# The later conditioning projection leaves the gate tiles and goes to attention branch B, with unsplit weights as the stationary operand

## The chip, the cores and the metric

The kernel runs on one core of one Trainium2 chip. The metric is the device time of one execution, in microseconds (us). Names of engines: PE is the TensorE's multiplication, PEld its weight load (every matmul in the trace has one of each), DVE is VectorE, ACT is ScalarE, POOL is GpSimd, SP is SyncE, which issues nearly all DMAs here.

## What is computed

One inference step of one layer for 1024 prompt tokens and 64 sample tokens (1088 columns, with a conditioning vector for each of the two). Everything is float32. Cut to what matters:

```
mod = silu(c) @ w_ada + b_ada               # w_ada is 1024 x 6144; two rows c: prompt, sample
sh1, sc1, gt1, sh2, sc2, gt2 = split(mod, 6)
h = rms_norm(x, g_norm1) * (1 + sc1) + sh1
z = h @ w_in                                 # q, k, v, index, gate_a, gate_b: 32 tiles of 128 columns
y_a = sparse top-256 attention (8 heads);  y_b = window attention with sinks (8 heads)
merged = sigmoid(gate_a) * (y_a @ w_oa) + sigmoid(gate_b) * (y_b @ w_ob)
x = x + gt1 * (merged @ w_out)
h2 = rms_norm(x, g_norm2) * (1 + sc2) + sh2
x = x + gt2 * (relu(h2 @ w_up)^2 @ w_down);  y = rms_norm(x, g_final)
```

The first third of `mod` (sh1, sc1) is needed before anything else. The other four parts (gt1, sh2, sc2, gt2: 4096 columns of w_ada, 16 MB) are first needed when `merged @ w_out` is added to x. They are what the change is about.

## The kernel before

The engines run programs of their own and meet at counting semaphores; each engine's order is the order of the code. There is no scheduler.

Dense products. Each float32 operand is split into a rounded part (`_hi`) and a rest (`_lo`), and a product is three matmuls in the one-pass format: hi.hi, lo.hi, hi.lo (L806, in `group_product`). A tile of 128 output columns is 8 k-steps x 3 products x 3 groups of 364 or 362 tokens: 72 matmuls. POOL splits each weight tile (L725, L727), two tiles ahead at most.

The 32 tiles of z come in four stretches. The last two lie beside the search for the 256th largest score: 32 rounds of bisection, in which DVE counts five blocks (L1656), and ACT the other two (L1301, `count_signs`), twice in each tile that it evacuates. 20 rounds lie in the ten tiles ahead of the gate tiles, the last 12 in the first six of the sixteen gate tiles (`T_GATE`). After the search DVE makes the selection masks.

The later part of `mod`, before: it is computed in the gate tiles. Its 4 MB per 1024 columns are loaded in 32 pieces of 512 KB (`load_ada_part`), POOL splits each (L752, L754, `split_ada`), and PE runs per piece 4 matmuls of 512 columns with the split silu(c) as stationary operand, 4 columns wide (L984, `ada_part`), after the first and the third token group of each gate tile. After every four pieces ACT copies the 4 x 512 result out (L1365) and PE turns and sums it with 4 small float32 matmuls against a 4 x 2 matrix (L993, `turn_ada`). At the end DVE adds the bias and makes `gain2` (L1542, L1549).

Then come transposes of the key cache and of token rows (L894, L1024), and the attention: 52 units of branch A, then 36 units of branch B (four pairs of heads, each with 8 query blocks and one sample unit). NA is the number of the first B unit. A B unit of two heads is, on PE: transposes of its probabilities (L1093, 4), the logits of the unit three ahead (L1065, L1066, 4 of 256 columns), the weighting of the values of the unit one behind (L1102 in `weigh_all`, 4 products of 64 columns in plain float32, which stand as 8 matmuls in the trace), and in the three units after a sample unit transposes of outputs (L1113). All the while DVE adds the biases and takes maxima, ACT takes exponentials. The queries of a head come by SP into one buffer `q_raw` (`load_q`), are rounded by ACT and split by POOL (L767); PE's logits of a new pair wait for it.

After B come the mix with the gates, the output projection and the two layers of the MLP, all L806.

Of the kernel before, what the change touches and what calls it, by code (L numbers as in the profile page):

```python
# [5 lines left out]
F32 = mybir.dt.float32  # L6

F32R = mybir.dt.float32r
# [5 lines left out]
P = 128  # L14
# [124 lines left out]
def hybrid_step(nc, x_prompt, x_sample, cache_k_a, cache_v_a, cache_kidx, cache_k_win, cache_v_win,  # L139
# [4 lines left out]
    with ExitStack() as ctx:  # L144
# [46 lines left out]
        silu_hl = keep("silu_hl", [P, KT, 4], F32R)  # L191
        pair_sum = keep("pair_sum", [4, 2])
# [30 lines left out]
        ada_raw = [at(f"ada_raw{s}", [P, 1024], F32, C + SEL_W + 1024 * s) for s in range(2)]  # L223
        ada_hi = at("ada_hi", [P, 1024], F32R, B + 14976)
        ada_lo = at("ada_lo", [P, 1024], F32R, B + 16000)
        ada_row = at("ada_row", [4, 512], F32, B + 9088)
# [68 lines left out]
        biasB = at("biasB", [P, 8, 2 * P], F32, C + SEL_W)  # L295
        biasBS = at("biasBS", [P, 4, 3 * CHUNK], F32, A)
# [145 lines left out]
        NGATE = NTILE - T_GATE  # L442
        NADA = 2 * NGATE

# [17 lines left out]
        def _(sp):  # L462
# [10 lines left out]
            for half in range(2):  # L473
                sp.dma_start(pair_sum[2 * half:2 * half + 2, :], ident_in[0:2, 0:2]).then_inc(sem("pair_sum_in"), 16)
# [59 lines left out]
            def load_ada_part(j):  # L534

                if j >= 2:
                    sp.wait_ge(sem("ada_split"), j - 1)
                i, kk = divmod(j, 4)
                sp.dma_start(ada_raw[j % 2][:, :].rearrange("p (k n) -> p k n", k=2),
                             bass.AP(w_ada.tensor, 2 * kk * P * 6 * DM + 2 * DM + 512 * i,  # L540
                                     [[6 * DM, P], [P * 6 * DM, 2], [1, 512]])).then_inc(sem(f"ada_raw_in{j % 2}"), 16)

# [33 lines left out]
            load_tile(T_GATE, 0)  # L576
            for q in range(NGATE):
                load_ada_part(2 * q)
                if q + 1 < NGATE:
                    load_tile(T_GATE + q + 1, (q + 1) % 2)  # L580
                if q == 12:
                    sp.wait_ge(sem("signs_counted"), SEL_BITS)
                    for half in range(2):
                        sp.dma_start(cacheA[:, :, half, :], cache_k_a[0, 0].rearrange("(t p) d -> p t d", p=P))\
                            .then_inc(sem("cacheA_in"), 16)
                load_ada_part(2 * q + 1)
            sp.wait_ge(sem("ada_split"), NADA)
# [66 lines left out]
            for hh in range(10, 16):  # L654
                load_q(hh)


# [11 lines left out]
            for g, _ in units[NA - 1]["turn"]:  # L669
                sp.wait_ge(sem(f"turned{g % 2}"), g // 2 + 1)  # L670
            load_mix_w(0, 0)
            load_mix_w(0, 1)
# [40 lines left out]
        def _(pl):  # L713
# [33 lines left out]
            def split_ada(j):  # L747

                pl.wait_ge(sem(f"ada_raw_in{j % 2}"), 16 * (j // 2 + 1))
                if j:  # L750
                    pl.wait_ge(sem("ada_job_done"), j)
                pl.tensor_copy(ada_hi[:, :], ada_raw[j % 2][:, :]).then_inc(sem("ada_hi_made"), 1)  # L752
                pl.wait_ge(sem("ada_hi_made"), j + 1)
                pl.tensor_tensor(ada_lo[:, :], ada_raw[j % 2][:, :], ada_hi[:, :].bitcast(F32),  # L754
                                 ALU.subtract).then_inc(sem("ada_split"), 1)

            split(0)
            for q in range(NGATE):
                split_ada(2 * q)
                if q + 1 < NGATE:  # L760
                    split((q + 1) % 2)
                split_ada(2 * q + 1)
# [29 lines left out]
        def _(pe):  # L792
# [25 lines left out]
            def project(trips, after=None):  # L818
                with loop(pe, trips, dict(per)) as i:
                    for u in range(2):  # L820
                        start_job()
                        for g, (c0, n) in enumerate(GROUPS):
                            pe.wait_ge(sem("h_lo_done"), -(-(c0 + n) // P))
                            group_product(u, KT, range(KT), slice(0, P), h_hi, h_lo, range(KT), c0, n, 3 * u + g, first=(g == 0))
                        if after:
                            after(i, u)
# [71 lines left out]
            def project_tile(u, between=None):  # L898

                start_job()  # L900
                for g, (c0, n) in enumerate(GROUPS):
                    pe.wait_ge(sem("h_lo_done"), -(-(c0 + n) // P))
                    group_product(u, KT, range(KT), slice(0, P), h_hi, h_lo, range(KT), c0, n, 3 * u + g, first=(g == 0))
                    if between:
                        between(g)
# [70 lines left out]
            def ada_part(j):  # L976

                i, kk = divmod(j, 4)
                pe.wait_ge(sem("ada_split"), j + 1)
                if kk == 0 and i:  # L980
                    pe.wait_ge(sem("ada_copied"), i)
                for k in range(2):
                    for p, w in enumerate((ada_hi, ada_lo)):
                        ins = pe.matmul(bank(6, 512, slice(0, 4)), silu_hl[:, 2 * kk + k, :], w[:, 512 * k:512 * k + 512],  # L984
                                        start=(kk == 0 and k == 0 and p == 0), stop=(kk == 3 and k == 1 and p == 1))
                ins.then_inc(sem("ada_job_done"), 1)

            def turn_ada(i):

                pe.wait_ge(sem("ada_copied"), i + 1)  # L990
                for t in range(4):
                    c = 8 * i + 2 * t
                    ins = pe.matmul(bank(7)[:, c:c + 2], ada_row[:, t * P:t * P + P], pair_sum[:, :], start=True, stop=True)  # L993
                ins.then_inc(sem("mod_turned"), 1)

            def beside_gate(q, g):

                if g == 0:
                    ada_part(2 * q)
                elif g == 2:  # L1000
                    ada_part(2 * q + 1)
                elif q and q % 2 == 0:
                    turn_ada(q // 2 - 1)

            pe.wait_ge(sem("pair_sum_in"), 32)
            for q in range(NGATE):
# [219 lines left out]
        def _(ac):  # L1226
# [134 lines left out]
            def ada_copy(i):  # L1361

                ac.wait_ge(sem("ada_job_done"), 4 * i + 4)
                ac.wait_ge(sem("mod_turned"), i + 1)
                ac.activation(ada_row[:, :], bank(6, 512, slice(0, 4)), ACT.Copy).then_inc(sem("ada_copied"), 1)  # L1365

            for q in range(NGATE):
                if q and q % 2 == 0:
                    ada_copy(q // 2 - 1)
                z_tile(q % 2, (zs.n + q - q % 2) * 8 + 16, bass.AP(zT, (T_GATE + q) * P * TOK, [[TOK, P], [1, TOK]]), q < 6)  # L1370
            ada_copy(7)


# [138 lines left out]
        def _(dv):  # L1512
# [13 lines left out]
            dv.wait_ge(sem("silu_done"), 1)  # L1526
            by_k = siluT[:, :].rearrange("p (s k) -> p k s", s=2)
            link(dv.tensor_copy(silu_hl[:, :, 0:2], by_k))
            link(dv.tensor_tensor(silu_hl[:, :, 2:4], by_k, silu_hl[:, :, 0:2].bitcast(F32), ALU.subtract))
# [9 lines left out]
            def mod_out(c0, n, b):  # L1539

                for s in range(2):
                    ins = dv.tensor_tensor(modT[:, c0:c0 + n, s], bank(b, 2 * n).rearrange("p (m s) -> p m s", s=2)[:, :, s],  # L1542
                                           vecT[:, c0:c0 + n], ALU.add)
                    link(ins)
# [23 lines left out]
            mod_out(0, 16, 6)  # L1568
# [152 lines left out]

            dv.wait_ge(sem("mod_turned"), 9)
            mod_out(16, 32, 7)
            gain(gain2, 4, 56)
            dv.sem_inc(sem("mod_done"), 1)
# [139 lines left out]
            for part in range(3):  # L1865
                turn_lo(7, part)

# [138 lines left out]
```

## Time and profile before

| | |
|---|---|
| device time, 3 runs | 1994.02 us median (1990.91 to 1996.86) |
| the profiled execution: its device time, its span | 1993.32 us, 1991.1 us |
| PE busy | 1836.5 us, 92% |
| PE weight loads busy | 1739.3 us, 87% |
| DVE, ACT, POOL busy | 1013.1, 588.9, 596.1 us |
| mean granted PE clock | 0.943 of full |

Times in rows count from the start of the span. A busy PE is not PE at its peak: matmuls are pipelined, so the mean duration of one is longer than the distance between two. The granted clock, PEclk, is 1.00 for 2.4 GHz and 0.50 for 1.2 GHz; values between are means over a stretch that holds both.

### The profile page before, as it was taken

What the parts mean: (1) busy time and instruction counts of PE and PEld (TensorE: products, weight loads), DVE (VectorE), ACT (ScalarE), POOL (GpSimd) and SP (SyncE); (2) the same over time, 40 slices, a digit from 0 to 9 for tenths busy, and PEclk for the clock granted to TensorE, in tenths of its full rate; (3) what the DMA queues carried; (4) which work ended last, traced back from release to release, by engine and by line L of the source; (5) the groups of instructions that cost most, each with busy time, mean ns of one, the idle gap of its engine ahead of it and who ended that gap; (6) DMA issues with size and microseconds to landing.
All of it is one profiled execution on the core that took longest, in us unless ns stands there. A gap on an engine that the chain in (4) does not pass through costs nothing.

```text
span 1991.1 us, 29516 instructions
## 1 busy us (share of the span) xinstructions
PE 1836.5 (92%) x10885; PEld 1739.3 (87%) x10885; DVE 1013.1 (51%) x2230; ACT 588.9 (30%) x1121; POOL 596.1 (30%) x337
## 2 busy tenths in 40 slices
PE   7699999899897999877999969999999999999996
PEld 2498999788786888777999959999999999999996
DVE  1648888899604555666464343343434243433344
ACT  3345565441014444455331052020202020101112
POOL 0322224568851101112232223332222223222220
PEclk9699999999997899977799979999999999999998
DMA  7420233344535122211245101111111111111112
GB/s 273 120 59 22 68 98 129 121 148 140 139 129 138 45 66 66 58 35 44 90 133 172 44 11 43 43 42 43 52 42 42 42 42 42 42 51 44 42 42 90
DMA packets 154752, 153.91 MB, mean 77 GB/s; under 512 B 20248, under 2 KB 129128, under 8 KB 154120
## 3 DMA queue, kind: packets, MB, share of 16 engines
q1 hardware_dynamic: 150760, 137.76, 23.7%
q10 hardware_dynamic: 3920, 15.19, 1.9%
q8 instruction: 45, 0.74, 0.2%
q14 instruction: 27, 0.22, 0.0%
HBM read 127.80 MB, written 25.19 MB: 77 GB/s over the span
## 4 chain that ended last, share of the span: by engine, by line
PE 69%; DVE 15%; ACT 5%; issue 4%; POOL 3%; DMA 2%; DVEq 0%; SPq 0%; ACTq 0%; POOLq 0%
PE psum L806 51%; DVE count_dump L1656 6%; PE psum L1102 5%; PE psum L1093 2%; PE psum L933 2%; PE psum L966 2%; PE psum L1065 1%; PE psum L1066 1%; PE psum L847 1%; PE psum L984 1%; DVE u_lo L1954 1%; DVE h_f L1578 1%; POOL ada_lo L754 1%; PE psum L1069 1%; DVE cand L1664 1%
## 5 line engine op out<-in xcount | busy, mean ns | idle before, releaser
L806 PE MATMUL psum<-h_hi,w_hi 128*128 128x362 f32 (+1 forms) x1440 | 479.2, 333 | 17.6 <-POOL h_lo L784 10.7
L806 PE MATMUL psum<-h_lo,w_hi 128*128 128x362 f32 (+1 forms) x1440 | 476.3, 331 | 0.0
L806 PE MATMUL psum<-h_hi,w_lo 128*128 128x362 f32 (+1 forms) x1440 | 475.3, 330 | 0.0
L725 POOL CAST w_hi<-w_raw 128x1024 fp32r<-128x1024 f32 x112 | 124.3, 1110 | 906.1 <-PEq L810 694.8
L806 PEld LDWEIGHTS psum<-h_hi,w_hi 128*128 128x128 f32 x1440 | 273.6, 190 | 26.3 <-POOL h_lo L784 12.6
L727 POOL TENSOR_TENSOR w_lo<-w_raw,w_hi 128x1024 fp32r<-128x1024 f32 x112 | 277.6, 2479 | 9.0
L1904 DVE SCALAR_TENSOR_TENSOR xT<-psum,modT,xT 128x64 f32<-128x64 f32 (+7 forms) x288 | 136.2, 497 | 275.1 <-PE psum L806 275.1
L806 PEld LDWEIGHTS psum<-h_lo,w_hi 128*128 128x128 f32 x1440 | 274.0, 190 | 1.4
L806 PEld LDWEIGHTS psum<-h_hi,w_lo 128*128 128x128 f32 x1440 | 273.9, 190 | 0.0
L806 PE MATMUL psum<-u_hi,w_hi 128*128 128x362 f32 (+1 forms) x768 | 253.0, 329 | 2.7 <-DVE u_lo L1954 2.7
L806 PE MATMUL psum<-u_lo,w_hi 128*128 128x362 f32 (+1 forms) x768 | 252.1, 328 | 0.0
L806 PE MATMUL psum<-u_hi,w_lo 128*128 128x362 f32 (+1 forms) x768 | 251.5, 327 | 0.0
L1492 ACT ACTIVATE u_sq<-u_relu 128x362 f32<-128x362 f32 (+1 forms) x96 | 48.8, 508 | 624.0 <-DVE u_relu L1949 624.0
L1954 DVE TENSOR_TENSOR u_lo<-u_sq,u_hi 128x362 fp32r<-128x362 f32 (+1 forms) x96 | 114.4, 1192 | 107.0 <-ACT u_hi L1494 107.0
L806 PEld LDWEIGHTS psum<-u_hi,w_hi 128*128 128x128 f32 x768 | 144.2, 188 | 5.0 <-issue 5.0
L806 PEld LDWEIGHTS psum<-u_hi,w_lo 128*128 128x128 f32 x768 | 144.5, 188 | 0.0
L806 PEld LDWEIGHTS psum<-u_lo,w_hi 128*128 128x128 f32 x768 | 144.4, 188 | 0.0
L1656 DVE TENSOR_SCALAR_CACHE_REDUCE count_dump<-score,thresh 128x384 f32<-128x384 f32 (+4 forms) x160 | 130.6, 876 | 1.1
L767 POOL TENSOR_TENSOR q_hl<-q_raw,q_hl 64x1088 fp32r<-64x1088 f32 x16 | 39.9, 2494 | 299.7 <-ACT q_hl L1389 280.2
L1949 DVE TENSOR_SCALAR u_relu<-psum 128x362 f32<-128x362 f32 (+1 forms) x96 | 51.1, 532 | 143.0 <-PE psum L806 143.0
L1301 ACT ACTIVATE sign_dump<-score,thresh 128x1024 f32<-128x1024 f32 x64 | 102.2, 1600 | 46.5 <-DVE thresh L1652 46.5
L1283 ACT ACTIVATE z_out<-psum 128x362 f32<-128x362 f32 (+1 forms) x78 | 36.3, 468 | 174.1 <-PE psum L806 174.1
(291 smaller groups left out, 3079.2 us busy)
## 6 DMA issues: line engine op xcount, KB each, us to landing
w_raw<-in_w_in SPq DMA_DIRECT2D x32, 512.0 KB, 4.9
ada_raw<-in_w_ada SPq DMA_DIRECT2D x32, 512.0 KB, 3.9
w_raw<-in_w_up SPq DMA_DIRECT2D x32, 512.0 KB, 4.1
w_raw<-in_w_down SPq DMA_DIRECT2D x32, 512.0 KB, 3.5
zT_scratch<-z_out ACTq DMA_DIRECT2D x27, 544.0 KB, 2.7
q_raw<-zT_scratch SPq DMA_DIRECT2D x32, 272.0 KB, 4.3
gate<-zT_scratch SPq DMA_DIRECT2D x16, 544.0 KB, 4.5
ada_w<-in_w_ada SPq DMA_DIRECT2D x4, 2048.0 KB, 9.3
```

Source lines behind the costliest of these rows:

```text
L725: pl.tensor_copy(w_hi[slot][:, :], w_raw[slot][:, :]).then_inc(sem("w_hi_made"), 1)
L727: pl.tensor_tensor(w_lo[slot][:, :], w_raw[slot][:, :], w_hi[slot][:, :].bitcast(F32), ALU.subtract).then_inc(sem("w_split"), 1)
L767: pl.tensor_tensor(q[64:P, :], q_raw[64:P, ::-1], q[64:P, :].bitcast(F32), ALU.subtract)\
L806: ins = pe.matmul(bank(b, n), w[:, k, wc], x[:, a, c0:c0 + n], start=(m == 0 and p == 0), stop=(m == len(wk) - 1 and p == 2))
L933: ins = pe.matmul(bank(4 + g, m), w[slot][:, k * P:k * P + P], x[:, k, c0:c0 + m], start=(k == 0 and p == 0), stop=(k == KT - 1 and p == 2))
L1102: ins = pe.matmul(bank(6 + u["n"] % 2)[:, HD * lane:HD * lane + HD], probT[s][0:n, m * P:m * P + P], values(u, kb), start=(kb == 0), stop= ...
L1301: ins = ac.activation(sign_dump[g % 2][r, 0:c.stop - c.start], score[r, c], ACT.Sign, scale=-1.0, bias=thresh[r, g:g + 1].bitcast(F32), ac ...
L1492: ac.activation(u_sq[:, s, 0:n], u_relu[:, s, 0:n], ACT.Square).then_inc(sem("u_squared"), 1)
L1656: return dv.tensor_scalar(count_dump[r, c], score[r, c], th[r, g:g + 1].bitcast(F32), None, op, ALU.add, accum_out=count[r, g:g + 1])
L1904: ins = dv.scalar_tensor_tensor(x, ps if isinstance(m, int) else ps.unsqueeze(1), gt, x, ALU.mult, ALU.add)
L1949: dv.tensor_scalar(u_relu[:, s, 0:n], bank(3 * (d % 2) + g, n), 0.0, None, ALU.max)\
L1954: dv.tensor_tensor(u_lo[:, d, c0:c0 + n], u_sq[:, s, 0:n], u_hi[:, d, c0:c0 + n].bitcast(F32), ALU.subtract).then_inc(sem("u_done"), 1)
```

## The change

The gate tiles lose all that stood between their groups, and become eight trips of the plain loop that the other tiles use, on SP, POOL and PE; ACT's loop over them keeps the last 12 rounds of the search. The later part of `mod` is computed in branch B: 32 chunks of 128 columns, each loaded whole (512 KB in rows of 512 bytes) into one of three buffers `ada_c`, not split, and used as the stationary operand in plain float32, 128 x 128 for each of 8 k-steps, against the two columns of silu(c). The result has the columns of `mod` on the partitions, so nothing needs to be turned. Chunk j goes to unit NA + j, between the waits of `weigh_all` and its products. The core of the diff:

```
-            for q in range(NGATE):
-                project_tile(q % 2, between=lambda g, q=q: beside_gate(q, g))
-            turn_ada(7)
-            pe.wait_ge(sem("mod_done"), 2)
+            project(8)
...
+            def ada_chunk(j):
+                pe.wait_ge(sem(f"ada_c_in{j % 3}"), 16 * (j // 3 + 1))
+                for k in range(KT):
+                    ins = pe.matmul(ada_bank(j)[:, 256 + 2 * j:258 + 2 * j], ada_c[j % 3][:, k, :], siluT[:, k::KT],
+                                    start=(k == 0), stop=(k == KT - 1))
+                ins.then_inc(sem("ada_used"), 1)
...
                 if u["n"] >= 2:
                     pe.wait_ge(sem("y_done"), u["n"] - 1)
+                if 0 <= u["n"] - NA < NADA:
+                    ada_chunk(u["n"] - NA)
                 for k, (g, before, tiles) in enumerate(groups):
                     weigh(u, g, before, tiles)
...
-            split(0)
-            for q in range(NGATE):
-                split_ada(2 * q)
-                if q + 1 < NGATE:
-                    split((q + 1) % 2)
-                split_ada(2 * q + 1)
+            splits(8, 2)
...
+            def load_ada_chunk(j):
+                if j >= 3:
+                    sp.wait_ge(sem("ada_used"), 4 + j - 2)
+                sp.dma_start(ada_c[j % 3][:, :, :],
+                             bass.AP(w_ada.tensor, 2 * DM + P * j, [[6 * DM, P], [P * 6 * DM, KT], [1, P]]))\
+                    .then_inc(sem(f"ada_c_in{j % 3}"), 16)
...
-            for hh in range(10, 16):
-                load_q(hh)
+            load_q(10)
+            q_after = {4: 11, 8: 12, 13: 13, 17: 14, 22: 15}
+            for j in range(NADA):
+                load_ada_chunk(j)
+                if j == 5:
...
+                    load_mix_w(0, 0)
+                    load_mix_w(0, 1)
+                if j in q_after:
+                    load_q(q_after[j])
```

DVE's six small operations (bias, `gain2`) move from ahead of the cache transposes to the end of branch B. Two tiny loads (`pair_sum`) at the very start and two DVE operations on silu(c) go.

POOL, the first two gate tiles, before: weight tiles (`w_raw`) and pieces of w_ada (`ada_raw`) in turn.

```order
L725 CAST w_hi_51<-w_raw_49 128x1024
L727 TENSOR_TENSOR w_lo_53<-w_raw_49,w_hi_51 128x1024
L752 CAST ada_hi<-ada_raw_97 128x1024
L754 TENSOR_TENSOR ada_lo<-ada_raw_97,ada_hi 128x1024
L725 CAST w_hi_52<-w_raw_50 128x1024
L727 TENSOR_TENSOR w_lo_54<-w_raw_50,w_hi_52 128x1024
L752 CAST ada_hi<-ada_raw_98 128x1024
L754 TENSOR_TENSOR ada_lo<-ada_raw_98,ada_hi 128x1024
```

Now the lines with `ada_` are gone there, and a weight tile's split waits only for the tile two before.

PE, branch B, before: the end of the first pair and the start of the next (`logit_b` are probabilities, `vb_tok` values, `kB` keys).

```order
L1102 MATMUL psum<-vb_tok_142,probT0_165 128x64 x4
L1093 MATMUL psum<-ident_55,logit_b2_161 128x128 x4
L1065 MATMUL psum<-kB_hi_183,q_hl4_151 128x128
L1066 MATMUL psum<-kB_lo_184,q_hl4_151 128x128
L1065 MATMUL psum<-kB_hi_183,q_hl5_152 128x128
L1066 MATMUL psum<-kB_lo_184,q_hl5_152 128x128
L1102 MATMUL psum<-vb_tok_142,probT1_166 128x64 x4
L1093 MATMUL psum<-ident_55,logit_b3_162 128x128 x4
L1065 MATMUL psum<-kB_hi_183,q_hl4_151 128x256
L1066 MATMUL psum<-kB_lo_184,q_hl4_151 128x256
```

The same place now (L1004 and L1005 are what L1065 and L1066 were, L1032 is L1093, L1041 is L1102):

```order
L1059 MATMUL psum<-siluT_65,ada_c1_182 128x2 x8
L1041 MATMUL psum<-vb_tok_135,probT0_158 128x64 x4
L1032 MATMUL psum<-ident_55,logit_b2_154 128x128 x4
L1004 MATMUL psum<-kB_hi_176,q_hl4_144 128x128
L1005 MATMUL psum<-kB_lo_177,q_hl4_144 128x128
L1004 MATMUL psum<-kB_hi_176,q_hl5_145 128x128
L1005 MATMUL psum<-kB_lo_177,q_hl5_145 128x128
L1059 MATMUL psum<-siluT_65,ada_c2_183 128x2 x8
L1041 MATMUL psum<-vb_tok_135,probT1_159 128x64 x4
L1032 MATMUL psum<-ident_55,logit_b3_155 128x128 x4
```

Eight products of two columns have come between the logits and the value products of every unit; the rest keeps its order.

SP, branch B, now: the loads of the queries used to stand in one row (`q_raw` x12, heads 10 to 15), and now stand between the chunks.

```order
L632 DMA biasBS<-rel_bias_scratch 64x4x192 x2
L467 DMA q_raw<-zT_scratch 64x1088 x2
L638 DMA ada_c_181<-in_w_ada 128x8x128
L638 DMA ada_c_182<-in_w_ada 128x8x128
L638 DMA ada_c_183<-in_w_ada 128x8x128
L638 DMA ada_c_181<-in_w_ada 128x8x128
L638 DMA ada_c_182<-in_w_ada 128x8x128
L467 DMA q_raw<-zT_scratch 64x1088 x2
```

A head's queries are now behind the chunk loads ahead of them, each of which waits until PE has used the chunk three before.

## Rows read from the trace of the kernel before

**Rows 1.** The page, chain that ended last: shares of the span by engine.

```profile
PE 69%; DVE 15%; ACT 5%; issue 4%; POOL 3%; DMA 2%; DVEq 0%; SPq 0%; ACTq 0%; POOLq 0%
```

**Rows 2.** Busy time by stretch: length, then PE, PEld, DVE, ACT, POOL busy (instructions), clock, DMA.

```profile
219.00:338.70 119.70, 119.70 (x721) 119.70 (x722) 106.65 (x343) 73.95 (x105) 39.93 (x22) 1.00 0.36 113
338.70:591.10 252.40, 233.40 (x1334) 211.49 (x1333) 175.26 (x315) 67.55 (x107) 177.80 (x92) 0.97 0.43 132
591.10:611.40 20.30, 10.75 (x56) 8.91 (x55) 8.55 (x13) 7.18 (x7) 2.49 (x1) 0.66 0.88 241
611.40:842.50 231.10, 208.63 (x1446) 191.97 (x1446) 126.09 (x383) 101.77 (x209) 24.55 (x19) 0.91 0.25 61
842.50:966.40 123.90, 96.64 (x573) 91.11 (x573) 74.91 (x325) 65.47 (x238) 19.57 (x14) 0.71 0.19 51
966.40:1991.10 1024.70, 984.70 (x5868) 976.02 (x5868) 408.50 (x629) 172.41 (x290) 284.50 (x162) 0.98 0.18 56
```

**Rows 3.** The gate tiles (338.7 to 591.1): a group of instructions, and two waits.

```profile
L984 PE MATMUL psum<-ada_hi,silu_hl 128*4 128x512 f32 x63 | 25.7, 408 | 19.0 <-POOL ada_lo L754 10.5 <-ACT ada_row L1365 8.5
...
POOL ada_hi L752 <- PE psum L984: 66.0, 18, 7.8
...
DVE modT L1542 <- PE psum L993: 64.7, 1, 64.7
```

**Rows 4.** Timeline of DVE, the last operation of the search's loop.

```profile
441.70 0.14 DVE L1679 TENSOR_SCALAR bit<-bit 128x1 int32<-128x1 int32 x1
```

**Rows 5.** Timeline after the gate tiles: start, length, instruction, [idle before it].

```profile
593.90 0.42 DVE L1542 TENSOR_TENSOR modT<-psum,vecT 128x32 f32<-128x32 f32 x2 [64.74 <-PE psum L993]
...
594.84 1.97 PE L894 MATMUL psum<-ident,cacheA 128*128 128x128 f32 x8 [0.97 <-DVEq L1725]
...
611.41 0.77 PE L1065 MATMUL psum<-kA_hi,q_hl 128*128 128x512 f32 x1 [5.30 <-POOL q_hl L767]
```

**Rows 6.** Timeline of weight loads: 128 columns each, against 2 and 1 moving columns.

```profile
384.90 0.96 PEld L993 LDWEIGHTS psum<-pair_sum,ada_row 4*128 4x128 f32 x8 [0.22 <-issue]
...
1164.05 2.65 PEld L1184 LDWEIGHTS psum<-ones,sq_sum 128*128 128x128 f32 x12
```

**Rows 7.** Stretches around L1184 (one moving column) and L1191 (128), columns of Rows 2.

```profile
1164.10:1167.40 3.30, 2.98 (x16) 2.88 (x15) 0.22 (x2) 0.02 (x1) 0.00 (x0) 0.50 0.00 0
1168.00:1170.80 2.80, 2.80 (x13) 2.80 (x14) 0.00 (x0) 0.00 (x0) 0.00 (x0) 0.50 0.00 0
1171.00:1174.20 3.20, 0.78 (x6) 0.52 (x4) 2.39 (x2) 1.06 (x1) 0.00 (x0) 1.00 0.00 0
```

**Rows 8.** Stretches of branch B without a PE wait, columns of Rows 2.

```profile
860.30:866.90 6.60, 6.59 (x33) 6.19 (x31) 3.34 (x19) 3.99 (x15) 0.00 (x0) 0.50 0.00 0
873.90:881.60 7.70, 7.70 (x66) 7.25 (x64) 6.21 (x34) 5.53 (x24) 0.00 (x0) 1.00 0.00 0
...
951.00:957.00 6.00, 6.00 (x32) 5.92 (x30) 3.06 (x17) 3.08 (x14) 0.00 (x0) 0.50 0.00 0
```

**Rows 9.** Branch B, what PE waited for: us in total, times, longest.

```profile
PE psum L1113 <- DVE yB_lo L1812: 11.1, 7, 2.8
PE psum L1065 <- POOL q_hl L767: 7.4, 3, 2.7
PE psum L1113 <- DVE yA_lo L1812: 4.3, 2, 2.5
```

**Rows 10.** Two stretches of branch B around a stall, columns of Rows 2.

```profile
882.00:885.00 3.00, 0.55 (x3) 0.58 (x4) 1.38 (x3) 1.59 (x3) 1.75 (x1) 0.86 0.00 0
885.00:888.00 3.00, 3.00 (x18) 3.00 (x17) 1.85 (x8) 1.33 (x6) 0.74 (x1) 0.57 0.32 88
```

**Rows 11.** The page, DMA issues: KB each, median us from issue to landing.

```profile
w_raw<-in_w_in SPq DMA_DIRECT2D x32, 512.0 KB, 4.9
...
q_raw<-zT_scratch SPq DMA_DIRECT2D x32, 272.0 KB, 4.3
```

**Rows 12.** Timeline of SP's queue at the start of the program.

```profile
1.67 0.62 SPq L474 DMA_DIRECT2D pair_sum<-in_ident  x2
```

More of the change, by code:

```diff
@@ L190, in hybrid_step @@
         siluT = keep("siluT", [P, 16])
-        silu_hl = keep("silu_hl", [P, KT, 4], F32R)
-        pair_sum = keep("pair_sum", [4, 2])
         w_tok = keep("w_tok", [P, NT, 8])
@@ L222, in hybrid_step @@
         ada_w = [at(f"ada_w{s}", [P, KT, 512], F32, B + 4096 * s) for s in range(2)]
[L223 to L226, printed above, removed]
         xT_out = [at(f"xT_out{s}", [P, KT, P], F32, B + 10240 + 1024 * s) for s in range(2)]
@@ L295, in hybrid_step @@
         biasB = at("biasB", [P, 8, 2 * P], F32, C + SEL_W)
+        ada_c = [at(f"ada_c{s}", [P, KT, P], F32, A + (2304, 12992, 14016)[s]) for s in range(3)]
         biasBS = at("biasBS", [P, 4, 3 * CHUNK], F32, A)
@@ L441, in hybrid_step, with ada_bank @@
         IDX_TILES = [T_QI + 1, T_QI + 2, T_QI + 3, T_KV]
-        NGATE = NTILE - T_GATE
-        NADA = 2 * NGATE
+        NADA = 4 * DM // P
+        def ada_bank(j):
+            return bank(6 + (NA + j) % 2)
         def q_spans(g, odd):
@@ L472, in _ @@
             sp.dma_start(swap[:, :], swap_in).then_inc(sem("swap_in"), 16)
-            for half in range(2):
-                sp.dma_start(pair_sum[2 * half:2 * half + 2, :], ident_in[0:2, 0:2]).then_inc(sem("pair_sum_in"), 16)
             sp.dma_start(onehot[:, :], onehot_in).then_inc(sem("table_in"), 16)
@@ L532, in load_tile @@
                 load_in(t - slot, slot)
[L534 to L541, printed above, removed]
             load_tile(T_KI, 0)
@@ L575, in _ @@
             twice(lambda r: kA_raw[r, :], lambda half: bass.AP(zT, T_KV * P * TOK, [[TOK, HD], [1, TOK]]), sem("kA_in"))
-            load_tile(T_GATE, 0)
-            for q in range(NGATE):
-                load_ada_part(2 * q)
-                if q + 1 < NGATE:
[L580 to L587, printed above, removed]
+            project(T_GATE, 8)
+            sp.wait_ge(sem("signs_counted"), SEL_BITS)
+            for half in range(2):
+                sp.dma_start(cacheA[:, :, half, :], cache_k_a[0, 0].rearrange("(t p) d -> p t d", p=P))\
+                    .then_inc(sem("cacheA_in"), 16)
             sp.dma_start(biasB[:, :, :], bass.AP(relF, 8 * RELS + REL0 - P - (P - 1), [[1, P], [RELS, 8], [1, 2 * P]]))\
@@ L667, in load_gates @@
                         .then_inc(sem(f"gate_in{u}"), 16)
[L669 to L672, printed above, removed]
+            load_q(10)
[3 more added lines that the diff above has]
+                if j == 5:
+                    for g, _ in units[NA - 1]["turn"]:
+                        sp.wait_ge(sem(f"turned{g % 2}"), g // 2 + 1)
+                    load_mix_w(0, 0)
+                    load_mix_w(0, 1)
+                if j in q_after:
+                    load_q(q_after[j])
             sp.wait_ge(sem("turned0"), mix_free[0])
@@ L816, in _, with project @@
             per = {jobs: 2, uses: 6}
-            def project(trips, after=None):
+            def project(trips):
                 with loop(pe, trips, dict(per)) as i:
@@ L896, in turn_cache, with project_tile @@
                 ins.then_inc(sem(signal), 1)
-            def project_tile(u, between=None):
+            def project_tile(u):
                 start_job()
@@ L903, in project_tile @@
                     group_product(u, KT, range(KT), slice(0, P), h_hi, h_lo, range(KT), c0, n, 3 * u + g, first=(g == 0))
-                    if between:
-                        between(g)
             project_tile(0)
@@ L974, in _ @@
             project(3)
[L976 to L1006, printed above, removed]
-                project_tile(q % 2, between=lambda g, q=q: beside_gate(q, g))
-            turn_ada(7)
-            pe.wait_ge(sem("mod_done"), 2)
+            project(8)
             pe.wait_ge(sem("cacheA_in"), 32)
@@ L1359, in _ @@
             z_evacuate(10, 3, select=True)
[L1361 to L1371, printed above, removed]
+            z_evacuate(16, 3, select=True)
+            z_evacuate(22, 5)
             ac.wait_ge(sem("out_stored"), 32)
@@ L1537, in _, with mod_out @@
             link(dv.memset(diag_r[0:64, 64:P].bitcast(F32), -1.0))
-            def mod_out(c0, n, b):
+            def mod_out(c0, n, ps, step=1):
                 for s in range(2):
-                    ins = dv.tensor_tensor(modT[:, c0:c0 + n, s], bank(b, 2 * n).rearrange("p (m s) -> p m s", s=2)[:, :, s],
-                                           vecT[:, c0:c0 + n], ALU.add)
+                    ins = dv.tensor_tensor(modT[:, c0:c0 + n:step, s], ps.rearrange("p (m s) -> p m s", s=2)[:, ::step, s],
+                                           vecT[:, c0:c0 + n:step], ALU.add)
                     link(ins)
@@ L1567, in _ @@
             dv.wait_ge(sem("mod_turned"), 1)
-            mod_out(0, 16, 6)
+            mod_out(0, 16, bank(6, 32))
             gain(gain1, 1, 48)
@@ L1719, in _ @@
                     .then_inc(sem("selected"), 1)
[L1722 to L1725, printed above, removed]
             keys_lo(kA_lo[:, :], kA_raw[:, :], kA_hi[:, :], "kA_hi_done", 1, "kA_lo_done")
@@ L1866, in _ @@
                 turn_lo(7, part)
+            dv.wait_ge(sem("ada_used"), 4 + NADA)
+            for odd in range(2):
+                mod_out(16 + odd, NADA - odd, ada_bank(odd)[:, 256 + 2 * odd:256 + 2 * NADA], step=2)
+            gain(gain2, 4, 56)
+            dv.sem_inc(sem("mod_done"), 1)
             dv.sem_inc(sem("mixed"), 6)
```

16 lines of the change are left out of this document (removed).

## The prediction

> **What bounds the kernel now.** I read the chain that ended last first: 69% of it is PE, and the next, DVE at 15%, comes mostly from the search [rows 1]. So each stretch has to be asked what PE does in it, and the busy times by stretch tell that [rows 2]. From 219.0 to 338.7 PE is busy without a gap: 721 matmuls in 119.7 us, ten tiles of 72, so 11.97 us for a tile. The sixteen gate tiles take 252.4 us, 15.8 us each. Then come 20.3 us of transposes and loads, branch A (231.1 us), and branch B: 123.9 us, in which PE is busy for 96.6 us at a mean clock of 0.71. The rest, 1025 us, is dense and is not touched.
>
> In the gate tiles the added time is all from the conditioning work. PE stands 19.0 us before L984 for POOL's and ACT's share of it, and POOL in turn stands 66.0 us until PE has used the last piece: the two hand a single pair of buffers to and fro [rows 3]. DVE has finished its masks 64.7 us before the last L993 comes [rows 3], that is at 529.2, and the search's loop at 441.7 [rows 4].
>
> **The change, part by part.**
>
> *Gate tiles.* Without the pieces a gate tile is what each of the ten before it is, with the same two rounds of search beside it in the first six: 16 x 11.97 = 191.5 us in place of 252.4, **60.9 us less**. The covers that have to hold: the search would now end near 219.0 + 16 x 11.97 = 410.5, plus a last round, about 416, since its rounds are tied to the groups that ACT evacuates; the masks take 529.2 - 441.7 = 87.5 us more, so until about 504, and PE ends its gate tiles at 530. DVE stays 26 us ahead; were it late by more, the excess would come off the gain. POOL and SP have only the tile's split and load, as in the ten tiles before.
>
> *After the gate tiles.* The cache transposes waited for the last L984 and L993, ACT's copy and DVE's six small operations: L894 starts at 594.8 though the last group ended at 591.1 [rows 5]. They now start 3.7 us earlier against that point, but ACT must round the keys first and the stored tile must come back from memory before the token transposes. I credit **2.5 us** of the 3.7 (ends: 0 and 3.7). The first logits, at 611.4 before, then come near 548.
>
> *Start.* Two tiny loads leave SP's queue ahead of the first operands, 0.62 us [rows 12]: **0.6 us less** (ends 0 and 0.7).
>
> *Branch B: the work that comes.* A chunk is 8 products in plain float32. The four products of a turn at L993 stand in the trace as 8 weight loads [rows 6], so a chunk is 16 matmuls, each with a load of 128 columns and almost nothing to stream. The two nearest operations are L993 (2 moving columns) at the full clock, 8 loads in 0.96 us, that is (0.96 - 0.19)/7 = 0.11 us from one to the next, and L1184 (1 moving column, 128 partitions) at half the clock, 12 in 2.65 us: (2.65 - 0.33)/11 = 0.21 us [rows 6]. A chunk costs 1.8 us at the one and 3.4 us at the other, and 32 of them 56 or 108 us. L984, whose work this replaces, streamed long columns over a load of 4; here the load is the cost.
>
> The Trainium skill ("TensorE: Matmul & The Clock Gate", section "LDWEIGHTS (loading the stationary operand)") gives a load as its columns over 1.2 GHz, 107 ns for 128, whichever clock is granted. By that rule the chunks would cost 55 us and no more, and with B's clock as it is the sum would come to about 1960 us. The two rows of group 6 speak against it at half the clock, so I give it no chance of its own.
>
> *Branch B: what it hides in, and the clock.* PE is idle for 27.3 us of B [rows 2], 22.8 of it in three kinds of waits [rows 9]: for DVE and ACT to clear a turned output's bank, and for POOL's split of a new pair's queries. A chunk stands ahead of each such place, so the others get that time; with 3.4 us per unit more I expect all but 2 us of the idle time to go. What then counts is PE's own pace. B has 573 matmuls of its own. Where it has no wait it runs 31 of them in 6.60 us at half the clock (0.21 us each) and 64 in 7.70 us at the full one (0.12) [rows 8]. So its own work is 120 us at half and 69 us at full clock, and with the chunks 229 or 125 us.
>
> Which clock? B is already at half for 58% of the time (mean 0.71). It falls after a stall: busy 0.55 of 3 us, then clock 0.57 with PE full [rows 10]. And being busy does not by itself bring it back: PE is busy for 6.59 of 6.60 us and stays at 0.50, and again from 951 to 957 [rows 8]. The nearest evidence for chunks is L1184: 16 matmuls of one column fill the 3.30 us from 1164.1, and the clock stays at 0.50; the 13 matmuls of L1191 after them, 128 columns each and paced the same, end with the clock at 1.00 [rows 7]. So I take a chunk to count for the clock as rest, not as work. About half of PE's time in B would then be rest, where today an unbroken run of real work barely lifts it. I forecast B at half clock nearly throughout, with full clock for a tenth of the time, mostly where output transposes lengthen the real work after a sample unit. Let f be the share of time at the full clock; the work takes 229/(1 + 0.83 f). The same formula with f = 0.42 gives 91 us for the work of before, and 96.6 were busy, so I add 5 us for changes between groups. f = 0.1: 211 + 5 + 2 idle = 218 us, **94 us more** than 123.9.
>
> *What else hangs on it.* SP: each chunk load waits for the chunk three before, and loads of this size and shape land in 4.9 us [rows 11]; two units last 7 us even at full clock, so PE doesn't wait for chunks. `load_q` for heads 11 to 15 is now behind them; it needs 4.3 us [rows 11], is issued two or more units ahead of ACT's rounding, and the rounding two units ahead of PE's use. Cost nothing, covered by units that have become longer. DVE's six operations at the end, at most 1.2 us, lie beside the first 12 matmuls of the mix.
>
> *Sum.* -60.9 - 2.5 - 0.6 + 94 = +30, on the profiled execution's 1993.3 us: **2023 us**. That execution is 0.7 us under the median, which I leave out.
>
> **The rivals.**
>
> 1. *The chunks warm PE up: faster.* They fill the gaps after which the clock fell, and PE in B becomes busy throughout. For it: B falls after stalls [rows 10]. Against it: group 7, and the busy half-clock stretches of group 8. At the full clock B is 125 us and some 8 us of stalls that shorter chunks leave, 133, so +9, and the whole comes to 1993.3 - 64 + 9 = 1938 us. It decides from f of about 0.32 on, where B costs less than the 64 us that the front gives back. The Trainium skill says it so (same page, section "Why this matters for your kernels"): keep TensorE busy without a break and it gets to the full clock, avoid gaps and it stays there. Chance 0.13.
> 2. *The clock stays as mixed as it is (f 0.25 to 0.45).* B lasts 197 to 174 us: 2002 down to 1979. For it: real work and chunks alternate, and the clock recovers today after runs of the same real work. Chance 0.13.
> 3. *The front gives less or B costs more:* queries late behind a chunk in SP's queue, five heads at up to 3 us, or f = 0, 229 + 7 = 236 us and 2041. Together up to 2055. Chance for over 2045: 0.08.
>
> The forecast's own case (f under 0.25, 2002 to 2045) has 0.66.
>
> **How the numbers follow.** The range reaches down to 1985 and up to 2050, and leaves out rival 1 and tails of the two others. Three tenths of a percent, 6 us, is what a measurement of this kernel can tell from no change. Faster by more: rival 1 and about half of rival 2, 0.19. Within: 0.06. Slower: the rest, 0.75.
>
> **What would show it.** In the changed kernel's profile: gate tiles at 12.0 us each and ending near 530, no DVE operation late there; B from about 778 to about 995; L1059's loads at 0.21 us from one to the next; PEclk in B near 0.55; the waits for q_hl and for y_lo gone. If B's clock is 0.8 or more, step "which clock" is wrong, and the whole is faster. If the gate tiles take 13 us or more, ACT's or DVE's rounds bound them, and the cover named above was not there.

## The result, and the profile after

The changed kernel takes 2040.8 us (median of 4 runs, 2039.7 to 2042.5) against 1995.4 us of the kernel before, a ratio of 1.0218 (95% interval 1.0192 to 1.0244): slower, as forecast, by some 45 us where 30 were forecast. Its profiled execution took 2039.67 us, with a span of 2037.5 us; against the 1991.1 us of before that is 46.4 us more.

Busy time by stretch of the changed kernel, columns as in [rows 2]:

```profile
338.40:529.50 191.10, 191.10 (x1153) 191.10 (x1152) 135.57 (x325) 66.12 (x105) 55.18 (x30) 1.00 0.31 93
...
547.30:785.50 238.20, 215.26 (x1445) 198.30 (x1445) 126.08 (x383) 102.03 (x209) 24.63 (x20) 0.87 0.25 61
785.50:1010.20 224.70, 218.24 (x1085) 213.78 (x1085) 71.31 (x328) 66.33 (x238) 19.60 (x14) 0.54 0.37 105
1010.20:2037.50 1027.30, 987.78 (x5868) 978.77 (x5868) 410.25 (x634) 172.46 (x290) 284.66 (x162) 0.97 0.18 56
```

Set beside [rows 2], the four stretches are the sixteen gate tiles, branch A, branch B and the dense rest. The gate tiles are now PE without a gap, 191.1 us in place of 252.4. Branch B is the opposite: 124 us have become 225, with PE busy for 97% of them, and at a mean clock of 0.54 in place of 0.71. The chain that ended last has gone over to PE, from 69% to 85% [rows 1]:

```profile
PE 85%; DVE 5%; ACT 3%; DMA 3%; issue 2%; POOL 1%; SPq 0%; DVEq 0%; ACTq 0%; POOLq 0%
```

The timeline of the changed kernel (start, length, instruction, idle time before it) at the ends of the search, of the masks and of the last gate tile, and at the first logits:

```profile
420.23 0.15 DVE L1615 TENSOR_SCALAR bit<-bit 128x1 int32<-128x1 int32 x1
...
482.26 3.19 DVE L1654 SCALAR_TENSOR_TENSOR selmask<-tie,over 64x2112 fp32r<-64x2112 f32 x1
...
529.46 0.33 PE L782 MATMUL psum<-h_hi,w_lo 128*128 128x362 f32 x1
...
547.51 0.77 PE L1004 MATMUL psum<-kA_hi,q_hl 128*128 128x512 f32 x1 [6.47 <-POOL q_hl L743]
```

The search ends at 420 and DVE's last mask operation at 485, 44 us ahead of PE: the cover held. The first logits come at 547.5, 63.9 us earlier than in [rows 5].

Now the weight loads of two chunks, an early one and a late one (L1059 is the chunk's product):

```profile
791.83 1.88 PEld L1059 LDWEIGHTS psum<-siluT,ada_c 128*128 128x128 f32 x16
...
992.33 3.53 PEld L1059 LDWEIGHTS psum<-siluT,ada_c 128*128 128x128 f32 x16
```

From one load to the next that is (1.88 - 0.19)/15 = 0.11 us in the first and (3.53 - 0.33)/15 = 0.21 us in the second, the two paces of [rows 6]. Three stretches say at which clock they were run:

```profile
791.70:798.30 6.60, 6.60 (x62) 6.60 (x61) 2.54 (x10) 4.54 (x16) 2.40 (x1) 1.00 0.69 179
798.50:829.00 30.50, 29.53 (x140) 28.89 (x139) 9.04 (x45) 8.92 (x32) 2.91 (x3) 0.50 0.50 142
914.60:1010.00 95.40, 91.99 (x429) 89.92 (x429) 30.11 (x130) 24.13 (x87) 6.29 (x5) 0.50 0.28 82
```

The first chunks meet the full clock, and it is gone behind them. It comes back for a few microseconds three times, the stretches below; for the last 95 us of B it doesn't rise once, though PE is busy for 96% of that time.

```profile
828.90:834.50 5.60, 5.60 (x44) 5.60 (x43) 2.63 (x15) 2.35 (x10) 0.00 (x0) 0.80 0.70 185
855.00:862.40 7.40, 7.31 (x45) 6.87 (x45) 2.54 (x10) 1.94 (x7) 0.00 (x0) 0.67 0.56 146
907.90:914.60 6.70, 6.27 (x43) 6.03 (x42) 1.75 (x5) 0.61 (x2) 2.50 (x1) 0.75 0.34 99
```

The groups of branch B with the chunks, and all that PE waited for there:

```profile
L1059 PEld LDWEIGHTS psum<-siluT,ada_c 128*128 128x128 f32 x512 | 105.1, 312 | 0.0
L1059 PE MATMUL psum<-siluT,ada_c 128*128 128x2 f32 x512 | 102.3, 330 | 0.0
```

```profile
PE psum L1032 <- DVE probT L1736: 3.5, 6, 0.7
PE psum L1004 <- DVE kBS_lo L1523: 3.3, 1, 3.3
PE psum L1052 <- DVE y_tok L1758: 0.7, 1, 0.7
PE psum L1052 <- DVE yB_lo L1744: 0.7, 1, 0.7
PE psum L1032 <- ACT esink L1342: 0.4, 1, 0.4
```

The one wait for `kBS_lo` ends at 785.7 and lies ahead of the stretch that is called B here but for its last 0.2 us; in the kernel before it lies ahead of B whole.

So the 100.8 us that B is longer are made of: 102.3 us of chunks, 19.3 us by which B's own work is slower (218.24 - 102.3 = 115.9 us in place of 96.6), less 20.8 us of idle time that they filled (27.3 down to 6.5). The waits for `q_hl` are gone, and of the 22.8 us of [rows 9] 0.7 are left, for a turned output's bank. Nobody waited for a chunk's load:

```profile
ada_c<-in_w_ada SPq DMA_DIRECT2D x32, 512.0 KB, 4.1
...
q_raw<-zT_scratch SPq DMA_DIRECT2D x32, 272.0 KB, 5.2
```

The whole is -63.9 up to the first logits, +6.9 in branch A (from the first logits on, 238.0 less 231.1), +100.8 in B, and +2.6 in the dense rest (1027.3 less 1024.7): 46.4.

### The profile page after: what moved, and what is told of

It reads as the page before. It is cut to its first block, busy times and chain, and to the rows that moved or that the text cites. A ratio compares the mean times of both kernels' runs of the same rounds, so it can differ in the third digit from the quotient of the medians.

```text
span 2037.5 us, 30280 instructions
## 1 busy us (share of the span) xinstructions
PE 1921.8 (94%) x11205; PEld 1847.9 (91%) x11205; DVE 969.6 (48%) x2230; ACT 584.2 (29%) x1113; POOL 470.5 (23%) x273
## 4 chain that ended last, share of the span: by engine, by line
PE 85%; DVE 5%; ACT 3%; DMA 3%; issue 2%; POOL 1%; SPq 0%; DVEq 0%; ACTq 0%; POOLq 0%
PE psum L782 60%; PE psum L1041 7%; PE psum L1059 5%; PE psum L1032 3%; PE psum L904 2%; PE psum L937 2%; PE psum L1005 2%; PE psum L1004 2%; PE psum L820 1%; DVE u_lo L1891 1%; DVE h_f L1514 1%; PE psum L1008 1%; DMA w_raw<-in_w_out 1%; DMA q_raw<-zT_scratch 1%; DMA out<-y_out 1%
## 5 line engine op out<-in xcount | busy, mean ns | idle before, releaser
L1059 PEld LDWEIGHTS psum<-siluT,ada_c 128*128 128x128 f32 x512 | 105.1, 312 | 0.0
```

What stands on the lines that cost most here:

```text
L1059: ins = pe.matmul(ada_bank(j)[:, 256 + 2 * j:258 + 2 * j], ada_c[j % 3][:, k, :], siluT[:, k::KT], start=(k == 0), stop=(k == KT - 1))
```

## The experiments

The theory of the prediction: a chunk, 16 weight loads with two columns behind each, is for the clock like rest. Rival: being busy is what counts, and something else in B held the clock down (the waits, the loads, the place in the program). The runs are read by the length and mean clock of B. "Own work" is what PE was busy for there beside the chunks, the busy time less the chunks' group. Each ratio is to the kernel before, timed again: 1999.5 us beside the runs with one k-step, with 128 and 32 columns and with chunks in the gate tiles, 1998.1 us beside the other four.

### One k-step of each chunk

Only the first of a chunk's 8 k-steps is multiplied; the loads stay whole. It leaves out seven eighths of the later conditioning.

```
-                for k in range(KT):
-                    ins = pe.matmul(ada_bank(j)[:, 256 + 2 * j:258 + 2 * j], ada_c[j % 3][:, k, :], siluT[:, k::KT],
-                                    start=(k == 0), stop=(k == KT - 1))
+                ins = pe.matmul(ada_bank(j)[:, 256 + 2 * j:258 + 2 * j], ada_c[j % 3][:, 0, :], siluT[:, 0::KT],
+                                start=True, stop=True)
```

> The changed kernel, but of the eight k-steps of each chunk only the first is multiplied (2 matmuls in the trace in place of 16); the chunk loads stay whole. The output lacks the rest of the later conditioning. My theory (the cost in branch B is PE's own pace over 512 matmuls with 128-column loads, mostly at half the clock): branch B falls from 224.7 us to 125 to 135 us, the gate tiles stay at 192 us, and the whole comes to 1940 to 1955 us, 45 us or so under the kernel before. Rival (the chunk loads, or the queries queued behind them on SP, hold B up): B stays above 200 us and the whole above 2015 us, as the loads and their order are unchanged.

Measured: 1949.4 us, 0.9753 (0.9714 to 0.9791).

```profile
773.70:918.50 144.80, 124.38 (x637) 118.84 (x637) 75.52 (x328) 65.83 (x238) 19.60 (x14) 0.59 0.60 163
...
L1058 PE MATMUL psum<-siluT,ada_c 128*128 128x2 f32 x64 | 13.4, 280 | 0.0
```

The loads and their order on SP are unchanged, and B is 79.9 us shorter: the products are what it pays for. But B came out longer than the 125 to 135 us that I expected: with two loads in each unit, 13.4 us in all, the clock was 0.59 where it was 0.71 without them, and B's own work 124.4 - 13.4 = 111.0 us in place of 96.6.

### The same chunk with more columns behind each load

The product keeps its weights and its loads. Only the moving operand changes: the two columns of silu(c) are repeated to 128 (then 32 and 64), which go to columns of the bank that are free or are written over by the next chunk. The output is the same.

```
-                    ins = pe.matmul(ada_bank(j)[:, 256 + 2 * j:258 + 2 * j], ada_c[j % 3][:, k, :], siluT[:, k::KT],
+                    ins = pe.matmul(ada_bank(j)[:, 256 + 2 * j:256 + 2 * j + 128], ada_c[j % 3][:, k, :],
+                                    siluT[:, k::KT].unsqueeze(1).broadcast_to([P, 64, 2]),
```

> The changed kernel with the same chunks and the same output, but each chunk product streams 128 columns in place of 2 (the two columns of silu(c) repeated 64 times; later chunks write over the copies). Same number of matmuls and of weight loads. My theory (a chunk counts as rest for the clock because it streams almost nothing, and the loads hide the streaming of 128 columns, as the pace of L1191 beside L1184 shows, 0.21 us both): the granted clock in branch B rises from 0.54 to 0.8 or more, B takes 135 to 165 us, the whole 1950 to 1980 us, faster than both kernels. Rival 1 (what counts for the clock is that PE is busy): nothing changes, B 225 us, 2040 us. Rival 2 (streaming adds to the loads): a chunk takes up to twice as long, B 300 us or more, 2110 us or more.

> As the kernel that streams 128 columns, but with 32 (the two columns repeated 16 times). My theory (columns streamed count for the clock): in between, branch B's clock 0.55 to 0.8 and B 170 to 220 us, the whole 1985 to 2035 us. Rival (busy time counts, not columns): as the changed kernel, 2040 us.

> The changed kernel with 64 moving columns in each chunk product (the two columns of silu 32 times over) in place of 2; same loads, same output. My theory: branch B's clock hangs on how much of the time columns stream, so this lies between the kernel with 32 columns (B 211 us at a mean clock of 0.59) and that with 128 (150 us at 0.93); nothing is added in time at full clock, since 64 columns still lie behind a 128-column weight load. I expect B 170 to 200 us, span 1978 to 2003 us. Rival: the clock gives way at a step, so that 64 columns already do all that 128 do: B 150 us or less, span 1955 to 1965 us. Second rival: nothing happens below 128 columns: B 210 us.

Measured, 128 columns: 1962.4 us, 0.9802 (0.9765 to 0.9838). Its branch B, the chunks' group there, and the longest wait:

```profile
781.90:932.00 150.10, 133.07 (x1086) 129.25 (x1086) 75.38 (x328) 66.11 (x238) 19.59 (x14) 0.93 0.55 153
...
L1059 PE MATMUL psum<-siluT,ada_c 128*128 128x128 f32 x512 | 67.6, 287 | 0.0
...
PE psum L1004 <- POOL q_hl L743: 8.9, 3, 3.0
```

One chunk at the full clock in this run:

```profile
869.25 1.87 PEld L1059 LDWEIGHTS psum<-siluT,ada_c 128*128 128x128 f32 x16
```

This is the run that decides. PE is asked for more work and is busy for less of the time (133.07 of 150.10, 89%), and its clock is 0.93. The chunks fall from 102.3 to 67.6 us and B's own work from 115.9 to 65.5: the waits for `q_hl` are back, and they cost less than the clock did. The 126 columns that nobody needs are free at the full clock: from one load to the next it is (1.87 - 0.19)/15 = 0.11 us, as with two columns.

32 columns: 2016.7 us, 1.0069 (1.0041 to 1.0098). 64 columns: 1966.6 us, 0.9812 (0.9773 to 0.985). Branch B of the one, then of the other:

```profile
776.20:987.60 211.40, 201.81 (x1086) 197.37 (x1086) 73.47 (x328) 66.51 (x238) 19.56 (x14) 0.59 0.40 112
```

```profile
785.20:941.10 155.90, 138.85 (x1086) 135.07 (x1086) 75.07 (x328) 66.20 (x238) 19.56 (x14) 0.89 0.52 147
```

With 64 columns I had expected something halfway (170 to 200 us) and was wrong: it stands close to 128, and nearer to the rival, that 64 columns do all that 128 do. The order of the four is that of the theory, the steps between them are not proportional to the columns.

### One k-step, with 128 columns

The first experiment with its one product widened in the same way; it leaves out the same part. It asks whether the clock that was lost there came from how little streamed.

```
-                ins = pe.matmul(ada_bank(j)[:, 256 + 2 * j:258 + 2 * j], ada_c[j % 3][:, 0, :], siluT[:, 0::KT],
-                                start=True, stop=True)
+                ins = pe.matmul(ada_bank(j)[:, 256 + 2 * j:256 + 2 * j + 128], ada_c[j % 3][:, 0, :],
+                                siluT[:, 0::KT].unsqueeze(1).broadcast_to([P, 64, 2]), start=True, stop=True)
```

> As the kernel that multiplies only the first k-step of each chunk (B 144.8 us at clock 0.59), but with 128 moving columns in that one product; it leaves out the other 7 k-steps of the later conditioning. It asks whether the clock lost in B there came from the lack of streaming: if so, 32 products of 128 columns give a little of it back (some 7 us of PE time added, against the half-clock share of B): B 125 to 143 us. Rival: the lower clock there comes from the waits and loads around the chunk and not from what streams: B 145 to 152 us.

Measured: 1937.8 us, 0.9674 (0.9605 to 0.9744).

```profile
775.60:906.80 131.20, 102.73 (x638) 97.83 (x638) 70.33 (x328) 65.84 (x238) 19.59 (x14) 0.75 0.68 180
...
L1058 PE MATMUL psum<-siluT,ada_c 128*128 128x128 f32 x64 | 16.3, 345 | 0.5 <-DMA ada_c<-in_w_ada 0.3
```

More columns, and B is 13.6 us shorter, at 0.75 in place of 0.59; the chunks' group is 16.3 us and B's own work 86.4 us in place of 111.0. Everything else of the unit is the same. That points to the chunk as what lost the clock in the first experiment, but each of the two kernels was profiled once, their timed runs overlap (1943.3 to 1956.9 us, and 1919.5 to 1945.6), and the kernel before shows B moving by 6 us between two executions (below).

### Chunks in the gate tiles

The unpadded chunks (2 columns) go where the pieces were before, one behind groups 0 and 2 of each gate tile, with two buffers; branch B is as before the change.

```
+                pe.wait_ge(sem(f"ada_c_in{j % 2}"), 16 * (j // 2 + 1))
+                for k in range(KT):
+                    ins = pe.matmul(bank(6)[:, 2 * j:2 * j + 2], ada_c[j % 2][:, k, :], siluT[:, k::KT],
+                                    start=(k == 0), stop=(k == KT - 1))
...
-            project(8)
+            for q in range(16):
+                project_tile(q % 2, between=lambda g, q=q: ada_chunk(2 * q + g // 2))
```

> The changed kernel's chunks (unsplit, 128 x 128 stationary, 2 columns) put back into the gate tiles, two in each, after the first and the third group, with two buffers; branch B is as it was before the change. Same output. My theory (a chunk costs 0.11 us per matmul at the full clock, and it is B's low clock that doubles this): the clock in the gate tiles stays near 1.00, they take 192 + 32 x 1.8 = 250 us, B 124 us, the whole 1985 to 2000 us, the same as before. Rival (an unsplit 128-column load against few columns costs 0.21 us wherever it stands, or brings the clock down wherever it stands): gate tiles 290 to 310 us, the whole 2030 to 2050 us.

Measured: 1982.5 us, 0.9917 (0.9892 to 0.9943), just under the 1985 to 2000 us expected. The dense stretch with the gate tiles (ten tiles before them included) up to the last chunk, the group of all 32 chunks, and branch B:

```profile
217.70:581.70 364.00, 364.00 (x2368) 364.00 (x2369) 234.90 (x658) 138.01 (x205) 93.50 (x50) 1.00 0.43 126
...
L954 PE MATMUL psum<-siluT,ada_c 128*128 128x2 f32 x512 | 58.9, 246 | 0.0
...
825.90:949.10 123.20, 95.13 (x573) 89.04 (x573) 74.56 (x325) 65.40 (x238) 19.60 (x14) 0.72 0.19 51
```

The same chunks, amid products of 362 columns, leave the clock at 1.00 and cost (364.0 - 310.8)/31 = 1.72 us each: 31 of them lie in the stretch, and 310.8 us is the same stretch of the changed kernel. So a narrow chunk does no harm to the clock by itself; it did in B, whose clock was mixed without it. What in B's own work keeps that clock at 0.71 wasn't tried.

### Columns that belong to no chunk

The kernel of the last experiment, with products into the free half of the output bank in each of the 36 units of B, whose result nobody reads: two of 256 columns, then four.

```
+                if u["n"] >= NA:
+                    for _ in range(2):
+                        pe.matmul(bank(6 + u["n"] % 2)[:, 256:512], ident[:, :],
+                                  siluT[:, :].unsqueeze(1).broadcast_to([P, 16, 16]), start=True, stop=True)
```

> The kernel with the chunks in the gate tiles (B 123.2 us at clock 0.72), with two products of 256 moving columns in each unit of branch B whose result nobody reads (float32, the identity as weights, into the free half of the output bank). Same output. Work added at full clock 32 units x 0.85 us = 27 us. If only streaming raises the clock, B's own work shrinks towards the 94 us that it takes in the kernel with 128 columns (150.1 less 32 x 1.76 us): B 121 to 135 us at clock 0.85 or more, span 1973 to 1987 us. Rival: it was the padded weight loads together with the columns: clock stays near 0.72 and B is 155 to 160 us, span about 2008 us.

> As the kernel before this one, with four such products in each unit (1024 columns, 32 x 1.7 us = 55 us at full clock), the same streaming that the chunks of 128 columns give. If streaming is what counts, B is as there, 145 to 155 us at 0.92 or more, span 1997 to 2007 us. Rival (it was more than streaming): B over 170 us at a clock near 0.72.

Measured: 1989.4 us, 0.9974 (0.9943 to 1.0005), and 2011.9 us, 1.0069 (1.0044 to 1.0095). Branch B and the filler's group, of the one with two products (with its branch A ahead, the shortest of all) and of the one with four. The expectations counted 32 units for the filler; it stands in 36.

```profile
601.10:824.50 223.40, 196.49 (x1445) 179.88 (x1445) 127.67 (x383) 101.36 (x209) 24.55 (x19) 0.97 0.26 65
...
824.50:959.70 135.20, 110.53 (x717) 101.42 (x717) 69.67 (x325) 65.74 (x238) 19.58 (x14) 0.90 0.18 50
...
L1074 PE MATMUL psum<-siluT,ident 128*128 128x256 f32 x144 | 40.3, 405 | 0.0
```

```profile
831.30:984.80 153.50, 136.37 (x862) 123.90 (x862) 74.79 (x325) 66.09 (x238) 19.58 (x14) 0.95 0.17 48
...
L1074 PE MATMUL psum<-siluT,ident 128*128 128x256 f32 x288 | 72.9, 399 | 0.0
```

Work that is pure addition lifts B's clock from 0.72 to 0.90 and 0.95, with the chunks elsewhere. PE is also busy for more of B there (82% and 89%, 77% without filler), but that alone isn't enough: the changed kernel has 97% at 0.54. What the padded chunks and the filler share is columns that stream. The filler doesn't pay. 40.3 us of filler make B 12.0 us longer, 72.9 us make it 30.3 us longer. The padding of the chunks pays: it costs no time at the full clock.

### Three profiles more

Branch A is the same work in all these kernels, yet it took between 223.4 us and 238.2 us in the ten profiles so far. Three kernels were profiled again to see whether that belongs to the kernel.

> The kernel before once more, for its profile alone. Branch A, whose work no kernel here changes, took 231.1 us at a mean clock of 0.91 in it and 223.4 to 238.2 us in the others. If this is chance from one execution to the next, A comes out elsewhere in 223 to 238 us here; if it belongs to the kernel, it is 230 to 232 us again.

> The changed kernel once more, for its profile alone: branch A was 238.2 us at 0.87. If that belongs to the kernel (what stands ahead of A in it), it is 237 to 239 us again; if it is chance, 223 to 236 us. Branch B in either case 215 to 226 us at 0.54 to 0.56.

> The kernel with 128 moving columns in each chunk product once more: branch A 235.2 us at 0.90 again if it belongs to the kernel, 223 to 238 us anywhere if it is chance; branch B 148 to 153 us at 0.93.

They took 2005.7, 2035.2 and 1948.7 us. Branch A, then B, of the kernel before, the changed one, and the one with 128 columns:

```profile
609.50:848.10 238.60, 216.99 (x1445) 199.99 (x1445) 126.14 (x383) 101.95 (x209) 24.59 (x19) 0.88 0.24 60
848.10:978.00 129.90, 100.59 (x574) 94.80 (x574) 74.13 (x325) 65.62 (x238) 19.59 (x14) 0.67 0.19 53
```

```profile
545.20:783.70 238.50, 215.30 (x1445) 198.30 (x1445) 126.25 (x383) 101.97 (x209) 24.52 (x19) 0.87 0.26 62
783.70:1008.40 224.70, 218.21 (x1085) 213.76 (x1085) 71.28 (x328) 66.51 (x238) 19.58 (x14) 0.54 0.37 104
```

```profile
545.70:769.60 223.90, 196.85 (x1445) 180.15 (x1445) 127.58 (x383) 101.36 (x209) 24.55 (x19) 0.96 0.27 66
769.60:919.50 149.90, 132.84 (x1085) 129.02 (x1085) 74.94 (x328) 66.06 (x238) 19.59 (x14) 0.93 0.56 154
```

One and the same kernel has A at 231.1 and 238.6 us, another at 235.2 and 223.9: from one execution to the next it moves by up to 11 us, with its clock. B is steady where its clock is near one end (224.7 twice; 150.1 and 149.9) and moves in between (123.9 and 129.9 before). The changed kernel had 238 us both times. What stands ahead of A in it doesn't fix that: the instructions up to the end of A are the same with one k-step and with 128 columns, and there A took 227.0 us and, in the second profile, 223.9 us.

Branch B of the kernel before and of those with whole chunks in B. "Busy by the working" is the prediction's 229/(1 + 0.83 f), f taken from the measured clock (f = 2 x clock - 1).

| kernel | columns per load | B us | clock | PE busy | own work | busy by the working |
|---|---|---|---|---|---|---|
| before | no chunks | 123.9 | 0.71 | 96.6 | 96.6 | |
| changed | 2 | 224.7 | 0.54 | 218.2 | 115.9 | 214.7 |
| 32 columns | 32 | 211.4 | 0.59 | 201.8 | 106.2 | 199.2 |
| 64 columns | 64 | 155.9 | 0.89 | 138.9 | 71.6 | 139.0 |
| 128 columns | 128 | 150.1 | 0.93 | 133.1 | 65.5 | 133.6 |

The chunks' groups that were taken off in the third and fourth row:

```profile
L1059 PE MATMUL psum<-siluT,ada_c 128*128 128x32 f32 x512 | 95.6, 356 | 0.0
```

```profile
L1059 PE MATMUL psum<-siluT,ada_c 128*128 128x64 f32 x512 | 67.3, 289 | 0.0
```

## Why the prediction was right, by its own steps

**Gate tiles, what follows them, start.** Forecast 60.9 + 2.5 + 0.6 = 64.0 us earlier at the first logits; measured 63.9. The sixteen tiles take 191.1 us where 191.5 were worked out. The search ended 4 us later than I had put it and the masks 19 us earlier; neither touched PE.

**Which clock.** The step that everything hung on. Forecast f = 0.1, mean 0.55; measured 0.54. That a narrow chunk counts as rest was read from one place, L1184 against L1191 [rows 7], and that evidence was thin: one stretch of each, behind stalls of 3.9 and 0.9 us. The runs bear it out: the same loads with 128 columns give 0.93, one narrow k-step 0.59 and one wide 0.75. The figure 0.1 itself was a judgement and not worked out from rows, so that it came out so close is partly luck. The place was right in the main: the full clock was there with the output transposes at 794 and 798 and in the two stretches from 855.0 and 907.9, and once without them, from 828.9. Rival 1, that filling the gaps warms PE up, is refuted by the changed kernel itself, whose PE is busy for 97% of B.

The Trainium skill ("TensorE: Matmul & The Clock Gate", section "Why this matters for your kernels") has that rival as its advice, to keep TensorE busy without a break. Here the busiest branch B has the lowest clock, 218.2 of 224.7 us at 0.54, and a less busy one 0.93, 133.1 of 150.1 us. Being busy without a break was not enough here; the trace doesn't bear the advice out for work that streams two columns behind each load.

**What a chunk costs.** The paces of 0.11 and 0.21 us from one load to the next came out as worked out; the formula gives PE's busy time in B within 4 us for all four kernels with whole chunks. The Trainium skill (same page, section "LDWEIGHTS (loading the stationary operand)") gives a load as its columns over 1.2 GHz, 107 ns for 128, and no other figure for the lower clock. The trace agrees at the full clock, 0.11 us, and shows 0.21 us at half.

**Branch B's sum.** Forecast 218 us and +94; measured 224.7 and +100.8. Two terms were small by a little. Being busy at f = 0.08 in place of 0.1 makes 214.7 for 211, of the 5 us for changes between groups 3.5 were there, so 218.2 for 216. The idle time is 6.5 us, not 2: the prediction took all kinds of waits together. Short waits for `probT`, 1.3 us before, are 3.5 now, and the last two waits for an output (0.7 each) and 0.8 us ahead of the mix's first product lie behind the last chunk, where nothing fills them.

**What was not forecast.** Branch A (+6.9 us) and the dense rest (+2.6) were taken as unchanged. Their instructions are. Of the 16.4 us between the forecast's +30 and the measured +46.4, 6.8 come from B and 9.5 from these two. Both move by as much as that from one execution to the next: in the second pair of profiles A took 238.6 us before and 238.5 us changed, and the rest 1025.5 and 1024.7. So the two terms are most likely chance of the executions compared. Why the changed kernel showed 238 us both times, with its four timed runs within 3 us, stays open.

**A kernel that beats both** came out of the test of the cause: the change with its moving operand widened to 128 columns, 0.9802 (0.9765 to 0.9838) of the time before, 37 us less. It keeps the 64 us of the front, and pays 26 us in B.

## What to carry to other kernels

Before you move small matmuls into a thin stage, ask what they stream and not how long they keep PE busy: weight loads with next to nothing behind them took the clock from all the work around them here, while the same operations in a dense stage cost only themselves. Where a product is bound by its weight load, fill the moving operand up to the width that hides behind the load, with copies if need be, if the stage's clock is below full. Filler that has no load to hide behind raises the clock too, but cost more here than it gave.

## What the runs showed that I had not expected

Columns without a use made the kernel some 80 us faster (2040.8 to 1962.4 us, 1.0218 to 0.9802 of the kernel before) at no other change. 64 columns behind each load do nearly as much as 128 (155.9 and 150.1 us of B), when 32 do little (211.4 against 224.7). Two narrow loads in each unit, 13.4 us of work in all, brought B's mean clock from 0.71 (0.67 in a second profile) to 0.59. And a stage with a mixed clock is not reproducible to better than some 5%: branch A of one kernel took 235.2 and 223.9 us, and the same instructions in all profiles 223.4 to 238.6 us.
